# Running log-decay sums carried through the first row of each tile instead of a product with ones

## The diff under test

The triangle gets a first row of ones (`later_first`). Row 0 of a tile's log decays is not used by the strict triangle, so it is overwritten with the running total of all nearer tiles, and one product gives the whole sum. The total for the next tile is row 0 of this tile's sums plus this tile's own saved row 0. Tiles now follow one another: `sums(p, 0)` sums the nearer tile of a pair (index 1), then row 0 of the farther one is set, then `sums(p, 1)` sums that. The product with ones, `la_sum` and its two words go. Two banks of sums alternate.

```diff
-        for rounded, exact in ((later_r, later), (ones_r, ones)):
-            nc.gpsimd.tensor_copy(rounded[:, :], exact[:, :]).then_inc(rounded_set, 1)
...
         for p in range(1, NPRE):
-            s = p % 2
             pool.wait_ge(la_done, through(p))
...
-            nc.gpsimd.tensor_tensor(la_sum[:, s, 1, :], la_sum[:, 1 - s, 0, :], la[:, 1 - s, 0, :], ALU.add
-                                    ).then_inc(la_summed, 1)
...
-            nc.gpsimd.tensor_tensor(la_sum[:, s, 0, :], la_sum[:, s, 1, :], la[:, s, 1, :], ALU.add).then_inc(la_summed, 1)
+            if p >= 3:
+                pool.wait_ge(row_set, nth(p - 1, 0, 1))
+            nc.gpsimd.tensor_copy(la_row[0:1, p % 2], la[0:1, p % 2]).then_inc(rows_saved, 1)
...
+        def round_la(p, part):
+            act.wait_ge(row_set, nth(p, part, 1))
             wk_free(p)
-            nc.scalar.activation(la_parts[0][:, p % 2], la[:, p % 2], ACT.Copy).then_inc(la_rounded, 1)
...
+            nc.scalar.activation(la_parts[0][:, p % 2, 1 - part], la[:, p % 2, 1 - part], ACT.Copy).then_inc(la_rounded, 1)
 
         def decays(p, part=1):
-            act.wait_ge(cum_ready, through(p, part))
+            act.wait_ge(cum_ready, nth(p, part))
+            if p < 2 and part:
+                act.wait_ge(early_totals, p + 1)
+            elif 1 < p < NPRE - 1:
+                act.wait_ge(row_set, nth(p + 1, 0, 1))
...
         for p in range(1, NPRE - 1):
             round_xn(p + 1)
             decays(p + 1)
             if p + 2 < NPRE:
-                round_la(p + 2)
+                round_la(p + 2, 0)
             round_kd(p + 1)
-            if p + 2 < NPRE:
-                round_sum(p + 2)
             if p + 3 < NPRE:
                 softplus(p + 3)
+            if p + 2 < NPRE:
+                round_la(p + 2, 1)
...
+        def early_total(p):
+
+            dve.wait_ge(cum_ready, nth(p, 1))
+            own_row = la_row[0:1, 1, 0, :] if p else la[0:1, 0, 0, :]
+            nc.vector.tensor_tensor(la_row[0:1, 2, p, :], tile_sums(p, 1)[0:1, :], own_row, ALU.add).then_inc(early_totals, 1)
+
+        def set_row(p, part):
+
+            dve.wait_ge(rows_saved, p)
+            to = la[0:1, p % 2, 1 - part, :]
+            if p <= 2 and part == 0:
+                dve.wait_ge(early_totals, p)
+                nc.vector.tensor_copy(to, la_row[0:1, 2, p - 1, :]).then_inc(row_set, 1)
+                return
+            before, of = (p, 0) if part else (p - 1, 1)
+            dve.wait_ge(cum_ready, nth(before, of))
+            nc.vector.tensor_tensor(to, tile_sums(before, of)[0:1, :], la_row[0:1, before % 2, 1 - of, :], ALU.add).then_inc(row_set, 1)
...
         add_stick(0, 2)
+        early_total(0)
         log_decay(1)
         decay_keys(0)
         add_stick(2, SB_H)
+        set_row(1, 0)
         split_kd(0)
...
+        set_row(1, 1)
         gate_stick()
+        early_total(1)
         split_xn(1, 0)
         log_decay(2)
         decay_keys(1)
+        set_row(2, 0)
         split_kd(1)
-        split_la(2)
-        split_sum(2)
+        split_la(2, 0)
         split_xn(1, 1)
+        set_row(2, 1)
         log_decay(3)
+        split_la(2, 1)
         for p in range(1, NPRE - 1):
             split_xn(p + 1, 0)
+            if p + 2 < NPRE:
+                set_row(p + 2, 0)
             decay_keys(p + 1)
             if p + 2 < NPRE:
-                split_la(p + 2)
+                split_la(p + 2, 0)
             split_kd(p + 1)
             split_xn(p + 1, 1)
-            if p + 2 < NPRE:
-                split_sum(p + 2)
             if p + 3 < NPRE:
                 log_decay(p + 3)
+            if p + 2 < NPRE:
+                set_row(p + 2, 1)
+                split_la(p + 2, 1)
...
+        def sums(p, part):
...
+                if p == 1:
+                    pe.wait_ge(kd_split, through(0, 0))
+                    pe.wait_ge(firsts_set, 2)
+                    pe.wait_ge(row_set, nth(1, part, 1))
+                    ops = [(later_first, la[:, 1, 1 - part, :])]
+                else:
+                    pe.wait_ge(firsts_set, 3)
+                    pe.wait_ge(*((v1_taken, 1) if p == 2 else (kd_split, through(p - 2))))
+                    pe.wait_ge(la_split, nth(p, part, 2))
+                    ops = [(later_r, word[:, p % 2, 1 - part, :]) for word in la_parts]
...
-        outer(0, 1, range(KC))
+        outer(0, 1, range(KC // 2))
+        sums(1, 0)
+        outer(0, 1, range(KC // 2, KC))
         logits(2)
-        sums(1)
+        sums(1, 1)
         logits(3)
-        outer(0, 0, range(KC))
+        outer(0, 0, range(6))
+        sums(2, 0)
+        outer(0, 0, range(6, KC))
         for p in range(1, NPRE):
             outer(p, 0, range(KC // 2))
             if p + 1 < NPRE:
-                sums(p + 1)
+                sums(p + 1, 1)
             if p + 3 < NPRE:
                 logits(p + 3)
             outer(p, 0, range(KC // 2, KC))
-            outer(p, 1, range(KC))
+            outer(p, 1, range(KC // 2))
+            if p + 2 < NPRE:
+                sums(p + 2, 0)
+            outer(p, 1, range(KC // 2, KC))
```

More of the change, by code:

```diff
@@ L834, in after_own @@
     kd_hi, kd_lo = (at(f"kd_{part}", [P, 2, 2, W], (33 + 4 * n) * KB, F32R) for n, part in enumerate(("hi", "lo")))
-    la_sum = at("la_sum", [P, 2, 2, W], 45 * KB)
+    la_row = at("la_row", [P, 3, 2, W], 45 * KB)
     diagonal = at("diagonal", [P, TILES, PAIRS, 2, DV], 45 * KB)
-    later_r, ones_r = (at(name, [P, P], 49 * KB + n * KB // 2, F32R) for n, name in enumerate(("later_r", "ones_r")))
+    later_first, later_r = at("later_first", [P, P], 51 * KB + KB // 2), at("later_r", [P, P], 52 * KB, F32R)
     ln_w, ln_c, x_own = at("ln_w", [P, D], 53 * KB), at("ln_c", [P, D], 57 * KB), at("x_own", [P, TILES, D], 61 * KB)
@@ L862, in after_own @@
     mem_ps = bank[:, 0, :].rearrange("p (s c t) -> p s c t", s=TILES, c=2)
-    cum, logit = bank[:, 2, :], bank[:, 3:5, :]
+    cum, logit = (bank[:, 1, :], bank[:, 2, :]), bank[:, 3:5, :]
     MT_BANKS = (5, 0, 6, 7)
@@ L877, in after_own @@
     g_hi, g_lo = own_parts(x_hi), own_parts(x_lo)
-    la_parts, sum_parts = ([w[:, n].rearrange("p k c -> p (k c)").rearrange("p (s i c) -> p s i c", s=2, c=W) for w in wk]
-                           for n in range(2))
+    la_parts = [w[:, 0].rearrange("p k c -> p (k c)").rearrange("p (s i c) -> p s i c", s=2, c=W) for w in wk]
     wv1 = [w[:, :, :, :].rearrange("p a k c -> p (a k c)") for w in wk]
@@ L917, in after_own @@
     wv_loaded, later_loaded, norm_loaded = sem("wv_loaded"), sem("later_loaded"), sem("norm_loaded")
-    rounded_set, la_rounded, la_split = sem("rounded_set"), sem("la_rounded"), sem("la_split")
+    firsts_set, la_rounded, la_split = sem("firsts_set"), sem("la_rounded"), sem("la_split")
     logit_ready, abs_done, exp_done, ln_done, la_done = (sem(n) for n in (
         "logit_ready", "abs_done", "sp_exp_done", "ln_done", "la_done"))
-    sum_split = sem("sum_split")
-    la_summed, sum_rounded, cum_ready, dec_done, kd_done, kd_rounded, kd_split = (sem(n) for n in (
-        "la_summed", "sum_rounded", "cum_ready", "dec_done", "kd_done", "kd_rounded", "kd_split"))
+    rows_saved, early_totals, row_set = sem("rows_saved"), sem("early_totals"), sem("row_set")
+    cum_ready, dec_done, kd_done, kd_rounded, kd_split = (sem(n) for n in (
+        "cum_ready", "dec_done", "kd_done", "kd_rounded", "kd_split"))
     xn_rounded, xn_split, m_done, mt_ready = sem("xn_rounded"), sem("xn_split"), sem("gm_done"), sem("mt_ready")
@@ L979, in sums_of, with tile_sums, nth @@
     def sums_of(p, part=1):
-        return logit[:, 0, 0:W] if p == 0 and part else cum[:, columns(p, part)]
+        return logit[:, 0, 0:W] if p == 0 and part else cum[p % 2 if p else 1][:, columns(p, part)]
     def through(p, part=1):
         return p + 1 + part
-    def summed(p):
-        return 2 * p + 1
+    def tile_sums(p, part):
+        if p == 0:
+            return sums_of(0, part)
+        return cum[p % 2][:, (1 - part) * W:(2 - part) * W]
+    def nth(p, part, first=0):
+        return 2 * (p - first) + 1 + part
     def head_rows(h):
@@ L1063, in _ @@
         pool.wait_ge(z_ready, NUNIT)
-        for rounded, exact in ((later_r, later), (ones_r, ones)):
-            nc.gpsimd.tensor_copy(rounded[:, :], exact[:, :]).then_inc(rounded_set, 1)
-        pool.wait_ge(la_done, through(0, 0))
-        nc.gpsimd.tensor_copy(la_sum[:, 0, 0, :], la[:, 0, 1, :]).then_inc(la_summed, 1)
-        pool.wait_ge(la_summed, 1)
+        nc.gpsimd.tensor_copy(later_first[:, :], later[:, :]).then_inc(firsts_set, 1)
+        pool.wait_ge(firsts_set, 1)
+        nc.gpsimd.memset(later_first[0:1, :], 1.0).then_inc(firsts_set, 1)
+        pool.wait_ge(firsts_set, 2)
+        nc.gpsimd.tensor_copy(later_r[:, :], later_first[:, :]).then_inc(firsts_set, 1)
         for p in range(1, NPRE):
-            s = p % 2
             pool.wait_ge(la_done, through(p))
[L1072 to L1075, removed]
```

(66 more changed lines are left out.)

## The program it belongs to

```python
log_a = jax.nn.log_sigmoid((ga @ w_a2 + b_a).astype(jnp.float32)) / GLA_GATE_NORM
...
G = jnp.cumsum(gb, axis=2)
...
G_last = G[:, :, -1]
k_dec = kb * jnp.exp(G_last[:, :, None, :] - G)
S = jnp.exp(G_last)[..., None] * S + jnp.einsum('bhck,bhcv->bhkv', k_dec, vb)
```

## Where the time went without the edit

| what | before |
|---|---|
| time, median of 3 runs | 366.62 us (366.04 to 408.24) |
| the profiled execution: time, span | 366.04 us, 365.0 us |
| cores in that execution | 363.5 to 365.0 us |
| PE busy | 354.8 us (97%), 2852 matmuls |
| DVE busy | 278.8 us (76%) |
| ACT busy | 215.5 us (59%) |
| POOL busy | 63.7 us (17%) |
| granted TensorE clock, mean of the slowest core | 0.996 |
| chain that ended last, by engine | PE 79%, DVE 8%, DMA 7%, ACT 3% |

### Its profile

The page is one execution under the profiler, slowest core; times in us unless marked ns, Lnnn a source line. Parts: engine busy times, 40 slices in busy tenths (PEclk is TensorE's granted clock), DMA queues, the critical chain, the costliest instruction groups (busy, mean ns, idle before and its releaser), DMA issues.

```text
span 365.0 us, 7133 instructions; the slowest of 8 cores (363.5 to 365.0 us)
## 1 busy us (share of the span) xinstructions
PE 354.8 (97%) x2852; PEld 346.1 (95%) x2852; DVE 278.8 (76%) x500; ACT 215.5 (59%) x417; POOL 63.7 (17%) x67
## 2 busy tenths in 40 slices
PE   8999999999999999999999999999999999999991
PEld 7899999999999999999999999999998999999881
DVE  3768999685887666877677777968997888796556
ACT  3677879774555444454444645447498898691322
POOL 8601000031000000000000005507641424100002
PEclk9999999999999999999999999999999999999998
DMA  7998333311030110301103002323378587630003
GB/s 188 293 275 285 123 118 117 115 62 67 4 117 1 59 57 2 117 0 37 81 2 118 0 16 102 122 110 115 118 239 277 211 312 262 199 117 2 0 2 115
DMA packets 7822, 41.56 MB, mean 114 GB/s; under 512 B 988, under 2 KB 1518, under 8 KB 3822
## 3 DMA queue, kind: packets, MB, share of 16 engines
q1 hardware_dynamic: 7358, 40.59, 32.5%
q10 hardware_dynamic: 432, 0.52, 0.4%
HBM read 40.06 MB, written 1.05 MB: 113 GB/s over the span
## 4 chain that ended last, share of the span: by engine, by line
PE 79%; DVE 8%; DMA 7%; ACT 3%; issue 1%; SPq 0%; DVEq 0%
PE bank L1729 37%; PE bank L1862 11%; PE bank L1928 6%; PE bank L645 5%; PE bank L1777 4%; PE bank L1766 3%; DMA gate<-in_w_own 3%; PE bank L1743 2%; DMA x_raw<-in_w_mem 2%; PE bank L1744 2%; PE bank L1846 2%; PE bank L709 2%; DMA x_raw<-in_first 2%; DVE store L445 1%; PE bank L1886 1%
## 5 line engine op out<-in xcount | busy, mean ns | idle before, releaser
L1729 PE MATMUL bank<-wvka_hi,x_hi 128*128 128x272 f32 (+1 forms) x224 | 65.2, 291 | 0.0
L1729 PE MATMUL bank<-wvka_hi,x_lo 128*128 128x272 f32 (+1 forms) x224 | 64.0, 286 | 0.0
L1729 PE MATMUL bank<-wvka_lo,x_hi 128*128 128x272 f32 (+1 forms) x224 | 63.8, 285 | 0.0
L1110 ACT ACTIVATE keep<-bank 128x512 f32<-128x512 f32 x28 | 16.8, 599 | 50.2 <-PE bank L1744 50.2
L1428 DVE TENSOR_TENSOR wT_lo<-bank,wT_hi 128x512 fp32r<-128x512 f32 (+1 forms) x32 | 21.5, 673 | 32.1 <-ACT wT_hi L1141 31.9
L1729 PEld LDWEIGHTS bank<-wvka_hi,x_lo 128*128 128x128 f32 x224 | 42.3, 189 | 0.0
L1729 PEld LDWEIGHTS bank<-wvka_hi,x_hi 128*128 128x128 f32 x224 | 42.3, 189 | 0.0
L1729 PEld LDWEIGHTS bank<-wvka_lo,x_hi 128*128 128x128 f32 x224 | 42.3, 189 | 0.0
L1141 ACT ACTIVATE wT_hi<-bank 128x512 fp32r<-128x512 f32 (+1 forms) x32 | 18.7, 585 | 35.6 <-PE bank L1766 35.4
L1412 DVE TENSOR_TENSOR_SCAN prod<-keep,carry 128x256 f32<-128x256 f32 x56 | 38.9, 735 | 0.0
L1729 PE MATMUL bank<-x_hi,wk_hi 128*128 128x256 f32 x128 | 36.9, 288 | 0.0
(11 more groups left out here) (331 smaller groups left out, 1116.2 us busy)
## 6 DMA issues: line engine op xcount, KB each, us to landing
x_raw<-in_xT SPq DMA_DIRECT2D x7, 1024.0 KB, 5.4
x_raw<-in_x_pre SPq DMA_DIRECT2D x5, 1024.0 KB, 6.5
x_raw<-in_w_gate SPq DMA_DIRECT2D x4, 1024.0 KB, 5.4
wo_raw<-in_w_out SPq DMA_DIRECT2D x4, 1024.0 KB, 9.7
x_raw<-in_w_gv SPq DMA_DIRECT2D x3, 1024.0 KB, 6.9
x_raw<-in_w_own SPq DMA_DIRECT2D x4, 512.0 KB, 10.3
x_raw<-in_w_mem SPq DMA_DIRECT2D x2, 1024.0 KB, 6.8
x_own<-in_x_pre SPq DMA_DIRECT2D x2, 1024.0 KB, 7.4
```

The lines of the kernel that those rows point to most:

```text
L1110: last = nc.scalar.activation(buf[:, s], z, ACT.Sigmoid, scale=scale)
L1729: last = nc.tensor.matmul(out, a, b, start=start, stop=stop)
```

## A guess before measuring

It expected waits of tile for tile through DVE and ACT to replace TensorE as the limit: steady pairs and entry together up to 2.5 us slower, less about 1.5 for GpSimd's additions, giving 367.6 us (364.2 to 370.2 in 8 of 10).

## Measured

New time over old: 1.0179, so slower.

| what | before | after |
|---|---|---|
| time, us | 366.62 | 372.9, 372.95 and 373.55 |
| ratio of after to before | | 1.0179, 95% interval 1.016 to 1.0198 |
| the profiled execution: time, span | 366.04, 365.0 | 372.9, 371.2 |
| median span of the eight cores | 364.2 | 370.5 |
| first to last outer product, by core | 48.0 on all | 53.5 on four, 53.9 to 54.1 on four |

The ratio leaves out the executions in which the cores of one die ran at a lower clock; with them the medians are 366.62 of 7 before and 389.46 us of 7 after.

A forecast was written before the change was run, and what follows sets the result against it.

The forecast's parts named there:

- ring: In the steady pairs, ACT and DVE steps wait for each other in turn: 7.9 us less 0.6, about 7.3 a pair.
- the four steady pairs: The pairs of outer products after the entry: forecast to lose 1 to 1.5 us instead of winning 1.9.
- the entry: From the first outer product to those following pair 2's sums: its second sum forecast to end about 1.5 us later.
- neighbours overlap: Deduction of some 0.6 us from the 7.9 us of summed steps on DVE and ACT, giving about 7.3 a pair.
- half split: One DVE split of half a tile, counted at about 0.42 us among the steps summed to 7.9 us.
- A credit that was not there: GpSimd's large additions go, which may shorten some DVE splits of x: about 1.5 us taken off.
- The value of the columns: Halved columns of TensorE's sums: 0.86 us for pair 1 and 5 x 0.47 for the rest, 3.2 us in all.

## Review

### Why the prediction was wrong

The forecast was 367.6 us, 1.0 us slower than before and at most 370.2; the kernel took 372.9 to 373.6.

**Main cause of the outcome: the order of the steps on VectorE and ScalarE, which closes a ring through both.** A pair of tiles took 7.88 us where the kernel before took 6.92 with TensorE always busy. Moving two row steps ahead on VectorE, with no instruction added or dropped, took the stretch of outer products from 53.6 us (with TensorE's entry order changed as well, which alone did nothing for the time) to 49.0. So 4.6 us hang on that order. On a core at full clock the outer products had lost 5.5 us: 3.4 in the four steady pairs and 2.1 in the entry, the stretch ahead of them. The new order gave back all of the 3.4 and 1.2 us of TensorE's smaller sums besides; the 2.1 us of the entry stayed.

**The ring was named, and its size was the step that failed.** The forecast added the parts of the ring to 7.9 us, then took off 0.6 by which neighbours overlap, and used 7.3. Measured: 7.88. In the chain of waits its eleven steps are 1.05, 1.15, 0.42, 0.59, 0.71, 0.61, 0.61, 1.21, 0.60, 0.41 and 0.32 us, together 7.68, and the handovers from engine to engine add 0.2. The same eleven operations last 8.0 us by the timeline, so neighbours overlap by 0.3, not 0.6, and the handovers take back 0.2 of that. The parts came to nearly the right sum by luck: the forecast had left out ScalarE's rounding of the decayed keys (0.61) and had counted a half split (0.42) that VectorE does while it waits for that rounding. Over the four pairs after the entry the kernel lost 3.4 us on a core at full clock and 2.5 on the slowest, which entered them later, against the 1 to 1.5 forecast.

**A credit that was not there.** The forecast took 1.5 us off because GpSimd's large additions go and VectorE's splits of x might shorten. They did shorten, from a mean of 1.28 us to 1.22, but the sum of the ring held them already at nearly that price, and 7.88 us is measured with the short ones.

**The value of the columns.** The forecast priced TensorE's smaller sums at 3.2 us, all on the path if TensorE stayed the limit. With the products with ones left out of the kernel before, and nothing else changed, 2.0 us were won: TensorE's own time fell as counted, 0.83 us came back as a wait for VectorE in the first pairs, and some 0.4 a pair later.

**The entry.** The forecast had the first sum of pair 1 come 1.2 us later, TensorE wait some 2 us ahead of the first sum of pair 2, and the entry end 1.5 us later than before. The two waits were 1.22 and 2.30 us, and the entry took 2.1 us longer on a core at full clock, 3.6 on the slowest. The forecast missed that four of eight cores then drop to a lower clock (a mean of 0.59 of 2.4 GHz over the next 4 us on one), where 18 outer products took 3.6 us instead of 2.3. The Trainium skill, page "TensorE: Matmul & The Clock Gate", Part 1 (the HAM clock gate), says that "the default state is throttled, and activity releases the throttle". On those four cores the trace agrees: the clock fell to 1.2 GHz about an idle stretch and rose again once TensorE had worked; on the other four the same idle stretch left it at 2.4. The lower clock cost 0.4 to 0.6 us at the end and not more, because VectorE and ScalarE were the path behind it. With the first sum of pair 2 computed later on TensorE no core dropped, and the kernel still took 373.1 us. That run rules out the lower clock as the main loss. It does not price the idle time, since the wait of 2.30 us only became one of 1.25 and one of 0.88; its chain of waits puts that time down to VectorE and ScalarE.

**1.0 us in a part that the change does not touch.** The forecast did not look there. One of ScalarE's three issues of the last stores took 1.67 us on every core, where none had taken over 0.47. Six already met waits added to ScalarE's program of the kernel before bring the same 1.66 us and 1.2 us of time. The page "Runtime: NRT & Kernel Launch" of the Trainium skill, section "Instruction fetch mechanics", calls the cost of crossing a block of instructions "mostly hidden"; if the slow issue is such a crossing, as an instruction packet of queue 14 in the same stretch suggests, it was not hidden here.

**What stays open.** With three steps moved (two rows on VectorE, one sum on TensorE) the kernel took 368.4 us, still 1.7 us above the one before. 1.0 us of that is the slow issue. In the outer products the entry still costs 2.2 us, where TensorE stands idle for 1.22, 1.25 and 0.88 us around the first sums, and the steady pairs win back 1.2 of it. Which other order would close these waits was not tried. Nor was the packet of instructions separated from the issue beside it.

### What to carry to other kernels

When work is taken off the busiest engine by making steps depend on each other, write down the new ring step by step through every engine's program order, every handover included, and deduct no more overlap than rows show: here 0.3 us between neighbours on one engine, against 0.2 us of handovers. If that sum is above the busiest engine's own time, look for steps in the ring that do not depend on it: here two small steps standing behind work that did not concern them cost 4.6 us. Price the first lap on its own: here it lost 2.1 us that no order of the steady steps gave back. And compare the two traces to the very last instruction, since six more waits in the program of one engine cost 1 us far from the change.

### What the runs showed of the hardware

- A VectorE addition on one partition and 256 columns took 0.41 us, a split of 256 columns on 128 partitions 0.42 us: the rows that were added are cheap in bytes only.
- GpSimd's copy of a single row of 512 elements on one partition went with a split of x on VectorE of 1.56 us instead of 1.2, in every split of the steady pairs that such a copy overlapped (1.51 to 1.56 us); the copy had started first. The page "SBUF — State Buffer" of the Trainium skill, section "SBUF: two separate sides", says that the port pair both use is an exclusive lock, taken by a VectorE operation with two SBUF inputs against a GpSimd one that reads SBUF; the trace agrees, and even one row of GpSimd's held VectorE up, by 0.35 us.
- The same 2.3 us of idle TensorE were followed by a lower clock on cores 2, 3, 5 and 7 and by none on cores 0, 1, 4 and 6; idle stretches of 1.25 us, with the sum moved, were followed by none on any.
- Six more waits in ScalarE's program, all met before they were reached, brought an issue of 1.66 us into the last stores, where none had taken over 0.47, and 1.2 us of time.
